# The opening of a gated two-branch encoder step: rows of x through two queues, another order of the first projections, fill-in matmuls

### What is the reference?

```python
h = _rmsnorm(x, norm_g)
proj = h @ w_in                                           # 1024 -> 4608
a, g_a, u, v, g_b, r_a, r_b = jnp.split(proj, idx, axis=-1)
pa = _pool_mix(a, prev_pool, pos0)                        # trailing means, windows 2/4/8/16
pa = einsum('blgc,gcd->blgd', pa, w_pool) * pool_scale
y_a = (silu(g_a) * pa) @ w_a
v_hat = _layernorm(v, ln_g, ln_b)
y_b = (silu(g_b) * _spatial_gate(u, v_hat, w_s, b_s)) @ w_b
merged = sigmoid(r_a) * y_a + sigmoid(r_b) * y_b
y = _rmsnorm(x + merged @ w_o, final_g)                   # v_hat of the sample rows and the last 15 rows of a are stored too
```

### What was edited?

The prompt's subtiles 0, 1 and 2, the halo and sample subtile 0 are now loaded on SyncE's queue, in this order; prompt subtile 3 and sample subtile 1 on ScalarE's queue behind the first square. The halo's transposes come third and not last. First halves of v of subtiles 0 and 1 come ahead of the transposes of subtile 2; the squares of subtiles 4 and 5 (the sample's) come ahead of the statistics of v. Eleven matmuls of ones by ones (128x512) are added, whose results nobody reads: two ahead of each of the first two transposes, three ahead of the first v, four ahead of the third transposes; a memset of the ones in `s_bf` is new. Of v's normalisations, that of subtile 0 stays on VectorE, and those of 1, 2 and 3 move to ScalarE. Weight loads are issued at other places between GpSimd's operations, and one of two calls of `make_invc` is gone.

```diff
--- before.py
+++ after.py
@@ -322,9 +322,19 @@
         def bfview(bank):
             return bank[:, :].bitcast(BF16).rearrange("p (k t) -> p k t", k=8)
 
-        def transpose_pe(xi, dst, kdst, n=P):
+        def fill(bank, bk, n):
+            def mm(e):
+                ins = None
+                for _ in range(n):
+                    ins = e.matmul(out=bank[:, :], lhsT=s_bf[:, 0, 0:P], rhs=s_bf[:, 0, :], start=True, stop=True)
+                return ins
+            if n:
+                S.add("pe", mm, [("s", 0)], [bk])
+
+        def transpose_pe(xi, dst, kdst, n=P, nfill=0):
             bank, bk = next_ps()
             ptv = bfview(bank)
+            fill(bank, bk, nfill)
 
             def tr(e):
                 ins = None
@@ -673,10 +683,14 @@
         x0.append(load_x_sub(t0, 1))
         kx["s1"] = (Wof[:, 0:1024], "wo_x")
         kx["h"] = (Wof[:, 1024:2048], "wo_h")
+        dma("sp", kx["h"][0][0:H, :], xh_d[:, :], [], ["wo_h"], "c", "loadxh")
+        x0.append(load_x_sub(t0, 2))
+        xs0 = load_x_sub(t1, 0)
         load_win(C_V)
         load_win(C_V + 256)
         S.add("dve", lambda e: e.memset(ones[:, :], 1.0), [], ["ones"])
         S.add("dve", lambda e: e.memset(neghalf, -0.5), [], ["neghalf"])
+        S.add("dve", lambda e: e.memset(s_bf[:, 0, :], 1.0), [], [("s", 0)])
         S.add("pool", lambda e: e.affine_select(out=identf[:, :], in_=ones[:, :], pattern=[[1, P]],
                                                 compare_op=ALU.is_equal, fill=0.0, base=0, channel_multiplier=-1),
               ["ones"], ["identf"])
@@ -690,9 +704,6 @@
         S.add("dve", lambda e: e.memset(WT32v[64:128, :, 0:64], 0.0), [], kW32)
         S.add("dve", lambda e: e.memset(WS32, 0.0), [], kS32)
 
-        x0.append(load_x_sub(t0, 3))
-        dma("sp", kx["h"][0][0:H, :], xh_d[:, :], [], ["wo_h"], "c", "loadxh")
-        dma("sp", kx["s1"][0], xs_d[P:2 * P, :], [], ["wo_x"], "c", "loadx")
         dma("sp", cols[:, 0:13], vecs_d[:, :], [], ["cols"], "c")
         load_spatial("sp")
         load_spatial_s("sp")
@@ -725,74 +736,98 @@
                                                                    in_=bankg[:, :]), [bkg], [("g_row", h)])
 
         subs = [(t0, s) for s in range(4)] + [(t1, s) for s in range(2)]
-        xk = [x0[0], x0[1], None, x0[2], None, "s1"]
-        vb = {}
-
-        def start_square(i):
-            pk = prep_square(xk[i])
-            load_weights(1 if i > 1 else 0)
-            return pk
-
-        def start_xpose(i, xi):
-            t, s = subs[i]
-            return transpose_pe(xi, t.hT[:, :, s * P:(s + 1) * P], t.khT[s])
-
-        def start_v(i, h=None):
+        xk = [x0[0], x0[1], x0[2], None, xs0, "s1"]
+        vb, pk, xi, cp = {}, {}, {}, {}
+
+        def sq(i):
+            pk[i] = prep_square("h", H) if i == "h" else prep_square(xk[i])
+
+        def sc(i):
+            xi[i] = prep_scale(pk[i])
+
+        def tr(i, nfill=0):
+            if i == "h":
+                cp[i] = transpose_pe(xi[i], hTh[:, :, :], "hTh", H)
+            else:
+                t, s = subs[i]
+                cp[i] = transpose_pe(xi[i], t.hT[:, :, s * P:(s + 1) * P], t.khT[s], P, nfill)
+
+        def vm(i, *hs, nfill=0):
             if i not in vb:
                 vb[i] = next_ps()
-            for hh in range(2) if h is None else (h,):
-                v_half(*subs[i], hh, *vb[i])
-
-        def start_stats(i):
-            return v_stats(*subs[i], *vb[i], i < 4)
+                fill(*vb[i], nfill)
+            for h in hs:
+                v_half(*subs[i], h, *vb[i])
+
+        def vs(i, dve=False):
+            return v_stats(*subs[i], *vb[i], dve)
 
         early = {}
         cb = spread_bs()
-        pk = start_square(0)
-        xk[2] = load_x_sub(t0, 2, (), "act")
-        xk[4] = load_x_sub(t1, 0, (), "act")
+        sq(0)
+        x0.append(load_x_sub(t0, 3, (), "act"))
+        xk[3] = x0[3]
+        dma("act", kx["s1"][0], xs_d[P:2 * P, :], [], ["wo_x"], "c", "loadx")
         S.add("act", lambda e: e.activation(out=identb[:, :], in_=identf[:, :], func=AF.Copy), ["identf"], ["identb"])
-        c = start_xpose(0, prep_scale(pk))
+        sc(0)
+        tr(0, 2)
         cb()
-        for i in range(1, 4):
-            xi = prep_scale(start_square(i))
-            c()
-            c = start_xpose(i, xi)
-            start_v(i - 1, 0)
-        for i in range(3):
-            start_v(i, 1)
-        xi = prep_scale(start_square(4))
-        c()
-        n0 = start_stats(0)
-        c = start_xpose(4, xi)
-        start_v(3)
-        xi = prep_scale(start_square(5))
-        c()
-        n1 = start_stats(1)
+        sq(1)
+        sc(1)
+        cp[0]()
+        tr(1, 2)
+        sq("h")
+        sc("h")
+        cp[1]()
+        tr("h")
+        vm(0, 0, nfill=3)
+        cp["h"]()
+        vm(1, 0)
+        sq(2)
+        sc(2)
+        tr(2, 4)
+        sq(3)
+        load_weights(1)
+        sc(3)
+        cp[2]()
+        tr(3)
+        cp[3]()
+        sq(4)
+        load_weights(1)
+        vm(0, 1)
+        vm(1, 1)
+        n0 = vs(0, True)
+        vm(2, 0, 1)
+        sc(4)
+        vm(3, 0, 1)
+        tr(4)
+        sq(5)
+        load_weights(1)
+        n1 = vs(1)
         n0()
-        c = start_xpose(5, xi)
+        sc(5)
+        cp[4]()
+        tr(5)
+        n2 = vs(2)
+        load_weights(1)
+        cp[5]()
+        n3 = vs(3)
+        load_weights(1)
+        vm(4, 0, 1)
+        n1()
         eb0 = gb_mm(t0, 0)
-        n2 = start_stats(2)
-        n1()
-        c()
-        start_v(4)
-        xih = prep_scale(prep_square("h", H))
-        n3 = start_stats(3)
         n2()
+        n3()
+        vm(5, 0, 1)
+        n4 = vs(4)
+        load_weights(1)
+        early[(t0, 0)] = gb_act(t0, *eb0)
         eb1 = gb_mm(t0, 1)
-        start_v(5)
-        load_weights(1)
-        transpose_pe(xih, hTh[:, :, :], "hTh", H)()
-        n4 = start_stats(4)
-        n3()
+        n5 = vs(5)
+        early[(t0, 1)] = gb_act(t0, *eb1)
         n4()
-        n5 = start_stats(5)
-        early[(t0, 0)] = gb_act(t0, *eb0)
-        early[(t0, 1)] = gb_act(t0, *eb1)
         n5()
-        load_weights(4)
-        load_weights(4)
-        make_invc()
+        load_weights(3)
 
         def set_up():
             setup_spatial()
```

### What does the profiler show before the change?

One profiled execution on the slowest core, in us unless ns is written; L12 is line 12 of the kernel. 1 busy time (PEld: TensorE's weight loads), 2 busy tenths in 40 slices (PEclk: granted clock), 3 DMA queues, 4 the chain that ended last, 5 costly groups with the idle time before them and its releaser, 6 DMA issues.

```text
span 831.8 us, 13064 instructions; the slowest of 8 cores (829.7 to 831.8 us)
## 1 busy us (share of the span) xinstructions
PE 801.5 (96%) x4032; PEld 389.1 (47%) x4032; DVE 490.8 (59%) x801; ACT 272.8 (33%) x456; POOL 119.2 (14%) x296
## 2 busy tenths in 40 slices
PE   5899899998999999999999999999999999999996
PEld 2665446643444444444444444444444444444442
DVE  3567435676564765458555765567655856466445
ACT  3333223324333424233432423242423433242222
POOL 2461401130001101030002101120102001110001
PEclk9999999999999999999999999999999999999998
DMA  8989782753023411514041603423060502420302
GB/s 206 149 118 172 127 211 45 174 187 96 1 54 99 143 61 26 127 63 141 1 84 69 193 11 39 114 96 108 14 129 37 177 2 39 113 102 1 104 1 102
DMA packets 50950, 77.68 MB, mean 93 GB/s; under 512 B 33385, under 2 KB 33385, under 8 KB 50626
## 3 DMA queue, kind: packets, MB, share of 16 engines
q1 hardware_dynamic: 46030, 62.03, 26.6%
q0 software_dynamic: 4560, 13.76, 10.3%
q10 hardware_dynamic: 292, 1.05, 0.4%
HBM read 64.75 MB, written 18.50 MB: 100 GB/s over the span
## 4 chain that ended last, share of the span: by engine, by line
PE 79%; DVE 10%; issue 5%; DMA 2%; POOL 2%; ACT 1%; DVEq 0%; POOLq 0%; ACTq 0%
PE ps L352 63%; PE ps L544 14%; DVE tmp L443 5%; DMA xr<-xp 2%; PE ps L499 1%; POOL stats L300 1%; DVE pa L450 1%; DVE fa L468 1%; ACT junk L560 1%; PE ps L373 1%; DVE carry L461 1%; DVE xr L556 1%; DVE tmp L431 0%; DVE stats L385 0%; POOL tmp L443 0%
## 5 line engine op out<-in xcount | busy, mean ns | idle before, releaser
L352 PE MATMUL ps<-hT,Win 128*128 128x512 bf16 (+1 forms) x2304 | 492.4, 367 | 1.7 <-DVE n_buf L392 1.0
L352 PEld LDWEIGHTS ps<-hT,Win 128*128 128x128 bf16 x2304 | 224.2, 98 | 239.5 <-issue 3.4
L531 DVE TENSOR_TENSOR tmp<-ps,tmp 128x512 f32<-128x512 f32 (+1 forms) x72 | 47.6, 662 | 141.9 <-PE ps L352 133.4
L298 POOL TENSOR_SCALAR stats<-stats 128x1 f32<-128x1 f32 x103 | 21.1, 205 | 640.8 <-ACT junk L308 313.0
L544 PE MATMUL ps<-Wo,mg 128*128 128x512 bf16 x512 | 111.8, 379 | 0.0
L523 ACT ACTIVATE tmp<-ps 128x512 f32<-128x512 f32 (+1 forms) x72 | 41.3, 574 | 147.7 <-PE ps L352 146.1
L544 PEld LDWEIGHTS ps<-Wo,mg 128*128 128x128 bf16 x512 | 50.1, 98 | 60.1
L556 DVE TENSOR_TENSOR xr<-ps,xr 128x512 f32<-128x512 f32 x68 | 46.8, 689 | 46.4 <-PE ps L544 42.0
L352 PE MATMUL ps<-s_bf,Wb 128*128 128x512 bf16 x256 | 66.6, 383 | 0.0
L352 PE MATMUL ps<-fa,Wa 128*128 128x512 bf16 x256 | 66.0, 380 | 0.4 <-DVE fa L468 0.4
L526 ACT ACTIVATE tmp<-ps 128x512 f32<-128x512 f32 (+1 forms) x72 | 41.3, 573 | 64.6 <-PE ps L352 64.6
(11 more groups left out here) (99 smaller groups left out, 516.1 us busy)
## 6 DMA issues: line engine op xcount, KB each, us to landing
xr<-xp SPq DMA_DIRECT2D x63, 512.0 KB, 8.3
yp<-xr SPq DMA_DIRECT2D x32, 512.0 KB, 2.7
Win<-w_in POOLq DMA_DIRECT2D x18, 512.0 KB, 16.8
Wo<-w_o POOLq DMA_DIRECT2D x2, 1024.0 KB, 12.7
Wa<-w_a POOLq DMA_DIRECT2D x4, 256.0 KB, 32.8
Wb<-w_b POOLq DMA_DIRECT2D x4, 256.0 KB, 33.9
xr<-xs SPq DMA_DIRECT2D x2, 512.0 KB, 7.5
ys<-xr SPq DMA_DIRECT2D x2, 512.0 KB, 3.4
```

What stands on the lines that cost most here:

```text
L352: ins = e.matmul(out=bank[:, 0:cols_n], lhsT=l, rhs=r, start=(i == 0), stop=(i == n - 1))
L531: S.add("dve", lambda e: e.tensor_tensor(out=sa[:, 0:T], in0=ya[:, 0:T], in1=sa[:, 0:T], op=ALU.mult), [kya, ksa], [ksa])
```

### What were the times without the change?

| what | value |
|---|---|
| time, median of 3 runs | 833.52 us |
| the profiled execution: its own time / span of its slowest core | 833.35 us / 831.8 us |
| TensorE (PE) busy | 801.5 us, 96% |
| VectorE (DVE) busy | 490.8 us, 59% |
| ScalarE (ACT) busy | 272.8 us, 33% |
| GpSimd (POOL) busy | 119.2 us, 14% |
| bytes moved by DMA | 77.68 MB, mean 93 GB/s |
| shares of the chain that ended last | PE 79%, DVE 10%, issue 5%, DMA 2%, POOL 2%, ACT 1% |

### Did it help?

The kernel needs nearly the same time, 0.39% less.

The kernel now takes 830.59 us (median of 7 runs; before, in the same comparison, 833.74): ratio 0.9961, 95% interval 0.9951 to 0.9971, 3.15 us less. The forecast was 7 us less.

A forecast was written before the change was run, and what follows sets the result against it. The prediction took TensorE's order of work behind late rows of x as the bound. Stage B's start moving from 47.13 to 37.4 gave 9.7 us, less 2.7 for new waits left 7: 826.5 us, range 822.5 to 831.5.

The forecast's parts named there:

- the first product of stage B starts at 47.13: TensorE before the change: the prediction's mark for stage B's start, said to come 9.7 us earlier, at 37.4.
- the work left to it after the change: TensorE ahead of stage B, from 22.2: three transposes, two halves and four whole v, two gate groups; 15.2 us, to 37.4.
- the 2.7 us allowed for new waits: Ahead of stage B: waits on the statistics and on free PSUM banks, taken off 9.7 us, leaving 7 us.
- The fourth rows did land where the third had: Rows of x on ScalarE's queue: the fourth were to land where the third did, their transposes starting at 22.2.
- the hole in the DMA stream at 40 to 45 us: Before the change, DMA share fell to 0.05 there; the engines were said to have room to deliver weights earlier.
- The later stages shifted nearly as a whole: Behind the opening: the later stages should shift as a whole, with 7 us staying.
- all run in idle time: The added fill-in matmuls on TensorE were said to run in idle time; no separate size given.
- Rows and weights that land some 10 us late: Opening: fourth rows and stage B's weights late, TensorE waiting, 835.5 us; slower by over 0.2% given chance 0.06.

### Why the prediction had the direction right and the size wrong

**Main cause of the outcome.** The change made the kernel 3.15 us faster (ratio 0.9961). Most of it comes from the order in which the rows of x arrive: with x put back on its former queues and the rest of the change kept, the kernel took 0.9985 of the time before, so 2.0 us of the gain are gone, and the two intervals don't overlap. With the change, the third 128 rows of the prompt (subtile 2) are squared from 16.51 us on, before those of subtile 3 land at 18.3; the third's scaling on VectorE ends at 20.22, before the fourth's can start (21.21), and the fourth transposes start at about 22.6 us. On the old queues the squares of both start only at 18.55 and 19.79, and the fourth transposes at 24.7. The other 1.2 us go with the rest of the new order; what of it is which was not separated. With three of v's normalisations put back on VectorE the kernel took 0.9977 (the intervals overlap, and its opening was not slower), without the first eleven fill-in matmuls 0.9962, no difference clear of the noise.

**The step that failed: "the first product of stage B starts at 47.13".** The prediction took this as the mark before, added up the work left to it after the change, came to 37.4, and so to 9.7 us. But in the trace of before, 24 matmuls that start at 42.76 us are already stage B's first three products; the row at 47.13 is the fourth, behind 3.65 us of matmuls and a wait of 0.72. So 47.13 minus 37.4 compared two different products, and 4.4 of the 9.7 us were never there: 5.4 were left, or 6.1 with that wait, which also went. Less the 2.7 us allowed for new waits that is 2.7 to 3.4, close to the measured 3.15, but by luck: two more terms were off, and they partly cancel. With the change, stage B's first product starts on the slowest core at about 41.0 us, 3.6 later than 37.4 and 1.8 earlier than 42.76.

**The allowance of 2.7 us for new waits was too small, and one kind was missing.** On the slowest core the last of the six transposes (sample subtile 1) waited 2.96 us, because GpSimd took statistics of v and a weight issue ahead of the inverse root that they needed. Waits on the statistics were allowed for. Not allowed for was the clock: behind that wait the granted clock was 0.57 from 32 to 36 us, and these transposes and the v behind them took 1.01 and 3.18 us for 0.61 and 1.91, 1.67 us more, 4.6 in all. Another 0.4 us is the third transposes, which the sum took as done by 22.2 and which start at 22.16, right ahead of the fourth. Against this the sum was some 1.6 us too long, since it added durations that overlap: 16 matmuls of v take 1.91 us, but the next group starts 1.75 behind them (37.55 to 39.30).

Two things bear out the price of the clock. In the same execution cores 1 and 2 waited 2.62 us but kept a clock of 1.00, and reached the set-up matmul of stage B (behind its first four products) at 44.7 us, the other six at 45.6 to 46.5. And with twelve fill-in matmuls put into the wait, the clock stayed at 1.00 on all eight cores, transposes and v took 0.61 and 1.91 us, and the set-up matmul came 1.1 us earlier (mean of cores). The kernel then took 0.9946 of the time before; this interval overlaps with the change's, so what it is worth in the time is less sure.

The Trainium skill, page "TensorE: Matmul & The Clock Gate", Part 1, section "What's actually happening", says that the half clock is the default and that activity releases it. The trace agrees in part: 0.57 behind an idle 2.96 us, 1.00 with the same gap filled, but also 1.00 behind an idle 2.62 us on two cores.

**Two orders that moved the wait and did not shorten the time.** With the last square and scaling put ahead of the statistics, the last transposes came 1.65 us earlier (30.1 for 31.8 us, means), but the v behind them (the fifth of six) then waited 1.51 us for the PSUM bank of the first, until its normalisation had read it; the kernel took 0.9970. With the weight issues moved away too and that normalisation first, the waits were 1.20, 1.16 and 1.22 us for the scaling and two banks, on the slowest core, and it took 0.9973. The program hands out TensorE's eight banks in turn. In this stretch the waits are for the scaling, behind the statistics, and for the normalisations that free the banks, and no longer for the rows.

**What was right.** The fourth rows did land where the third had: their square starts at 18.32 us, where that of the third started at 18.36 before. No weight was waited for, and the hole in the DMA stream at 40 to 45 us was filled. The later stages shifted nearly as a whole: 2.4 us at stage B's set-up matmul, 2.7 at stage M's first product with `Wa`, 3.05 in the mean span. The first eleven fills did not all run in idle time: without them the third transposes came 2 us earlier. They neither cost nor gave anything clear of the noise in the time, since the fourth transposes wait for their rows, and the halves of v ahead of them bring TensorE to its full rate without the fills. Rows and weights that land some 10 us late, the prediction's way to a slower kernel, did not come; their price of 835.5 us does not follow from its own terms, since 826.5 and 10 make 836.5.

### What carries over to other kernels?

Before two times are subtracted, count the matmuls between the two marks in both programs, so that both name the same product; a row that stands out because of the wait ahead of it can be the fourth product of its stage. Where an opening is paced by data that arrive, put into the waits what is ready, and look for the next resource in line (here PSUM banks held until a normalisation has read them). A gap on TensorE can cost twice: by its length, and by what the next microseconds cost at the lower clock, here 1.67 us behind a gap of 2.96 on the slowest core.

### What did the runs show of the hardware that was not expected?

Cores of one execution differ by the clock, with nearly the same waits. With the change, cores 0 to 3, 5 and 7 all waited 2.62 us ahead of the last transposes; cores 1 and 2 kept a granted clock of 1.00 from 32 to 36 us, the others had 0.58 to 0.69. With the last square and scaling put earlier, cores 0 and 1 had waits that agreed within 0.3 us but clocks of 1.00 and 0.50, and reached the set-up matmul 3.1 us apart; a later wait, where core 0's clock fell, halved that. The time is that of the slowest core, so a gap that costs the clock on some cores can cost it in the time.

At the span's start the granted clock on record does not fit the durations: before, the window from 20 to 25 us reads 1.00, while 8 matmuls of a half of v took 1.91 us at 23.04 and 16 took 1.91 us at 30.78. The durations have to be read. The Trainium skill, page "TensorE: Matmul & The Clock Gate", Part 1, section "Seeing it yourself", warns that single clock events in a trace are not to be fully trusted.

GpSimd's small operations are held up by VectorE's scaling. Timelines of GpSimd and VectorE on the slowest core of the changed kernel:

```profile
27.54 0.80 POOL L298 TENSOR_SCALAR stats<-stats 128x1 f32<-128x1 f32 x1
...
29.57 0.19 POOL L298 TENSOR_SCALAR stats<-stats 128x1 f32<-128x1 f32 x1
...
27.00 1.28 DVE L317 SCALAR_TENSOR_TENSOR xn<-xr,stats,g_row 128x1024 bf16<-128x1024 f32 x1 [1.37 <-POOL stats L300]
```

An operation on one column that takes 0.19 us took 0.80 when it began inside a scaling, and ended as the scaling ended (28.34 against 28.28). GpSimd's next operation started 0.95 us behind its start, and 0.34 behind the start of the one that took 0.19. The same happened at 31.10 (0.80 us, to 31.90 against 31.85) and at 19.63 (0.65 us, to 20.28 against 20.22). That is 0.6 us, and the one at 27.54 is on the chain that the last transposes wait for. The Trainium skill, page "SBUF — State Buffer", section "Who interferes with whom", says that a VectorE instruction with two SBUF inputs contends with a GpSimd instruction that reads SBUF. The trace agrees.
